# An encoder of two layers on one core: VectorE's additions first in a slot, weight differences and factor ends moved, keys turned a head later

## The chip, the core and the metric

One core of a Trainium2 chip runs the whole program in one launch. The metric is the device time of that launch in microseconds. Five engines work side by side, each through its own list of instructions in order, and meet at semaphores: TensorE (PE in the rows; PEld is its weight load), VectorE (DVE), ScalarE (ACT), GpSimd (POOL), and SyncE (SP), which issues the DMAs.

## The reference

`x` has 1024 tokens of 1024 features in float32. Two layers follow, each `x <- x + W_out(mixer(u) * silu(g))` with `[u, g] = RMSNorm(x) W_in`. The first mixes by pooling over four windows; the change doesn't touch it. The second is attention in three groups of eight heads, a query seeing 64 keys on either side at a distance of 1, 4 or 16 tokens; the groups are merged by their softmax denominators:

```python
for g, (window, dil) in enumerate(ATT_GROUPS):          # ((128, 1), (512, 4), (2048, 16))
    q = rotary(rms_norm(qkv[:, :, g, 0], q_norm[g]), pos, ROPE_DIM, ROPE_THETA)
    k = rotary(rms_norm(qkv[:, :, g, 1], k_norm[g]), pos, ROPE_DIM, ROPE_THETA)
    o, lse = dilated_window_attention(q, k, qkv[:, :, g, 2], dil, window // (2 * dil))
    outs.append(o); lses.append(lse)
weights = jax.nn.softmax(jnp.stack(lses, axis=0), axis=0)
o = jnp.einsum('gbsh,gbshe->bshe', weights, jnp.stack(outs, axis=0))
y = o.reshape(B, S, ATT_WIDTH) * jax.nn.silu(gate)
return y @ w_out
```

## The kernel before

Products are float32, made of three passes each over a rounded high part and the difference to it (the low part): `three`, lines 1183 to 1185. So every weight is split before use: ScalarE writes the high part and VectorE the difference.

The last stage, which alone the change touches, begins at about 1365 us, when all queries, keys, values and gates lie in DRAM. It is written as one loop over steps and slots on each of TensorE, VectorE and ScalarE. There are six chunks, each one group of four heads (half of the heads), in the order of `CHUNKS`, and a chunk has eight blocks of 128 queries. Step t = 8 c + b is block b of chunk c, so t runs from 0 to 47, and 8 steps of pure output work follow. A step has four slots, one for each head: slot n = 4 t + h, below (t, h). Steps 32 to 39 are chunk 4 (the group at distance 4), steps 40 to 47 chunk 5 (the third group, with only 128 keys to a block, so that its slots are shorter).

In a slot TensorE turns the softmax weights of three slots ago (line 1478), makes scores (1470), and multiplies the turned weights of four slots ago with the values (1498). VectorE copies turned weights out of PSUM (`take_pt`, line 2150, tile `pt`) and masks the new scores with their maximum (`row_max`, 2141, tile `pp`); a maximum also lets TensorE have the scores' bank again. ScalarE takes the exponentials (2655). Once a step queries of the next step and keys of the next chunk are turned by four transposes each (1428) into bank 2 and copied out by ScalarE (2599 and 2647). Bank 2 holds one thing at a time: a turning waits until the one before it has been copied out.

Beside that, 16 output rows m (two halves of 8 blocks) are merged, gated, turned and projected, each some steps after its heads are done: `merge_step(m)` is 34 + m for the first half, 36 + m for the second, and `row_at(t, lag)` names the row whose merge step lies `lag` before t. For a row:

- factors: from the maxima and sums of the three groups VectorE takes differences (`factor_terms`, 2159 to 2162), ScalarE exponentials (2675), VectorE the normalised weights (`factors`, 2170 to 2176: three products, two sums, a reciprocal, a product; below the factor end). `FACTORS` names the steps: 32 for the whole first half, 42, 44, 46 and 48 for two rows of the second each.
- merge: for rows 0 to 11 GpSimd multiplies the third group by its factor (1166), VectorE the other two (`merge`, 2189), and GpSimd then adds them (1171, twice) and multiplies by the gate (1174). Rows 12 to 15 are merged by ScalarE and VectorE.
- one step later the row is turned into bank 2 (`turn_gated`), ScalarE copies the high part (2682), VectorE writes the low part (`y_low`, 2210).
- two steps later two half products of 12 matmuls (`project_out`, slots 0 and 2; for rows 6 and 7 spread over steps 42 to 45) go to one PSUM bank, and VectorE adds each to the residual (`add_rows`, line 2219, tile `xb`, called `both` in the rows). A half product waits for the addition of the one before it.

The second half of `w_out` is split in the same loop: `out_high` on ScalarE and `out_low` (2225) on VectorE, 16 parts, of which parts 8 to 15 lie in steps 40 to 45; the raw parts come in four loads per half (`OUT_LOADS`), each waiting for differences that free its place.

What sets the order is the order of the calls in the three loops, the small tables beside them (`FACTORS`, `OUT_SPLITS`, `OUT_LOADS`), and the waits. No scheduler moves anything.

Of the kernel before, what the change touches and what calls it, by code (L numbers as in the profile page):

```python
# [37 lines left out]
def encoder_program(nc, x, pool_norm, pool_w_in, pool_w_group, pool_scale, pool_w_out, att_norm, att_w_in,  # L38
# [10 lines left out]
    HALF = 4  # L49
# [85 lines left out]
    with ctx:  # L135
# [381 lines left out]
        def row_at(t, lag):  # L517
# [7 lines left out]
        STAT_LOADS = {TB + 4: (0, 0), 2 * TB + 4: (0, 1), 3 * TB + 4: (1, 0), 5 * TB + 1: (1, 1)}  # L525
        OUT_SPLITS = {HALF * (8 + v) + 3: v for v in range(2 * HALF)}
        OUT_SPLITS.update({HALF * t + h: 2 * HALF + v for v, (t, h) in enumerate(
            ((40, 3), (41, 1), (41, 3), (42, 1), (43, 1), (43, 3), (44, 1), (44, 3)))})
        OUT_LOADS = {2: (0,), 3: (1,), 10: (2,), 12: (3,), 14: (4,), 16: (5,), 42: (6,), 43: (7,)}

# [29 lines left out]
        def projected(t, h):  # L560

            if (t, h) in SPREAD:
                return SPREAD[t, h]
            m = row_at(t, 2)
            return (m, h // 2) if h in (0, 2) and m is not None and m not in SPREAD_ROWS else None
# [615 lines left out]
        def _(pe):  # L1181
# [356 lines left out]
            for n in range(HALF * END):  # L1538
# [11 lines left out]
                if h == 0 and t + 1 < NSTEP:  # L1550
                    turn_queries(t + 1)
                if h == 2 and t + TB < NSTEP:
                    turn_keys(t // TB + 1, t % TB)
# [3 lines left out]
        def _(dve):  # L1557
# [670 lines left out]
            for n in range(HALF * END):  # L2228
                t, h = n // HALF, n % HALF
                if 0 <= n - LAG < NHEAD:  # L2230
                    take_pt(n - LAG)
                if n < NHEAD:
                    row_max(n)
                if h == 0 and t in FACTORS:
                    factor_terms(*FACTORS[t])
                if projected(t, h - 1):
                    add_rows(*projected(t, h - 1))
                if h == 2 and row_at(t, 1) is not None:
                    y_low(row_at(t, 1))
                if row_at(t, 0) is not None:  # L2240
                    merge(row_at(t, 0), h)
                if h == 3 and t in FACTORS:
                    factors(*FACTORS[t])
                if n - 2 in OUT_SPLITS:
                    out_low(OUT_SPLITS[n - 2])


        @block.scalar
        def _(act):
# [454 lines left out]
            for n in range(HALF * END):  # L2704
# [13 lines left out]
                if h == 3 and 1 <= t <= NSTEP:  # L2718
                    take_u(t - 1)
                if h == 2 and t + TB < NSTEP:  # L2720
                    take_keys(t // TB + 1, t % TB)
                if n in OUT_SPLITS:
                    out_high(OUT_SPLITS[n])

# [51 lines left out]
```

## Time and profile before

| | |
|---|---|
| three runs | 1686.1, 1686.62, 1687.33 us; median 1686.62 |
| the profiled execution | 1687.58 us; its span 1685.8 us |
| TensorE busy | 1654.3 us, 98% of the span |
| VectorE, ScalarE, GpSimd busy | 1148.0, 838.8, 272.2 us |
| granted TensorE clock | 1.00 |

A row of the timeline gives the start in us from the span's start, the duration, the engine, line and operation, what is written and read, and behind it in brackets the idle time before and what ended it. A matmul's recorded end is modelled: the next often starts before it, so the time that is lost in a wait can be somewhat more than the idle time in brackets. Buffer numbers are left out, and tiles that share a place go by one name: `both` is also the residual, the gates and the first two groups' outputs, `turn` and `turnh_f` also the third group's.

### The profile page before, as it was taken

What the parts mean: (1) busy time and instruction counts of PE and PEld (TensorE: products, weight loads), DVE (VectorE), ACT (ScalarE), POOL (GpSimd) and SP (SyncE); (2) the same over time, 40 slices, a digit from 0 to 9 for tenths busy, and PEclk for the clock granted to TensorE, in tenths of its full rate; (3) what the DMA queues carried; (4) which work ended last, traced back from release to release, by engine and by line L of the source; (5) the groups of instructions that cost most, each with busy time, mean ns of one, the idle gap of its engine ahead of it and who ended that gap; (6) DMA issues with size and microseconds to landing.
All of it is one profiled execution on the core that took longest, in us unless ns stands there. A gap on an engine that the chain in (4) does not pass through costs nothing.

```text
span 1685.8 us, 23715 instructions
## 1 busy us (share of the span) xinstructions
PE 1654.3 (98%) x8256; PEld 1400.2 (83%) x8256; DVE 1148.0 (68%) x1961; ACT 838.8 (50%) x1948; POOL 272.2 (16%) x292
## 2 busy tenths in 40 slices
PE   7999999999999999999999999999999999999999
PEld 6888888878888787888888888888888889998877
DVE  5886677688975687576868357774468336666575
ACT  5443334332431463475656246573456268895453
POOL 2000000004312100141423013240023000005440
PEclk9999999999999999999999999999999999999999
DMA  5133333484511433332332414332334756767784
GB/s 190 51 118 119 120 118 100 157 308 159 175 54 47 136 105 131 124 119 82 125 113 88 146 62 161 105 115 88 125 112 139 229 173 218 248 211 230 248 263 156
DMA packets 146277, 243.12 MB, mean 144 GB/s; under 512 B 17265, under 2 KB 55153, under 8 KB 145137
## 3 DMA queue, kind: packets, MB, share of 16 engines
q1 hardware_dynamic: 141264, 224.31, 40.0%
q10 hardware_dynamic: 4896, 17.30, 2.8%
q8 instruction: 68, 1.11, 0.3%
q14 instruction: 49, 0.39, 0.1%
HBM read 161.75 MB, written 79.82 MB: 143 GB/s over the span
## 4 chain that ended last, share of the span: by engine, by line
PE 89%; DVE 5%; DMA 2%; issue 2%; ACT 2%; POOL 0%; SPq 0%; ACTq 0%; DVEq 0%
PE pair L1183 26%; PE pair L1185 25%; PE pair L1184 25%; PE pair L1498 4%; PE pair L1470 3%; PE pair L1428 3%; PE pair L1478 2%; DMA raw<-in_pool_w_group_dram 1%; PE pair L1204 0%; ACT w L2315 0%; DMA raw<-in_att_w_in_dram 0%; DVE w L1708 0%; DMA xs<-in_x_dram 0%; DMA raw<-in_pool_w_in_dram 0%; DVE w L1658 0%
## 5 line engine op out<-in xcount | busy, mean ns | idle before, releaser
L1183 PE MATMUL pair<-w,turnh 128*128 128x512 f32 x640 | 249.1, 389 | 1.2 <-DVE turnl L1715 1.2
L1185 PE MATMUL pair<-w,turnl 128*128 128x512 f32 x640 | 249.0, 389 | 0.0
L1184 PE MATMUL pair<-w,turnh 128*128 128x512 f32 x640 | 249.0, 389 | 0.0
L1183 PE MATMUL pair<-w,hTh 128*128 128x512 f32 x544 | 213.9, 393 | 1.4 <-DVE xs L1664 0.7
L1185 PE MATMUL pair<-w,hTl 128*128 128x512 f32 x544 | 212.0, 390 | 0.0
L1184 PE MATMUL pair<-w,hTh 128*128 128x512 f32 x544 | 211.8, 389 | 0.0
L2574 ACT ACTIVATE both<-pair 128x512 f32<-128x512 f32 x160 | 94.2, 592 | 177.9 <-PE pair L1185 169.8
L2075 DVE TENSOR_TENSOR both<-pair,both 128x512 f32<-128x512 f32 x120 | 81.6, 687 | 111.8 <-PE pair L1185 111.4
L2585 ACT ACTIVATE dump<-both 128x128 f32<-128x128 f32 x384 | 119.4, 311 | 63.9 <-DVE both L2075 51.4
L1183 PEld LDWEIGHTS pair<-w,turnh 128*128 128x128 f32 x640 | 120.1, 188 | 26.5 <-DVE turnl L1715 1.7
L1185 PEld LDWEIGHTS pair<-w,turnl 128*128 128x128 f32 x640 | 120.1, 188 | 25.0
L1184 PEld LDWEIGHTS pair<-w,turnh 128*128 128x128 f32 x640 | 120.1, 188 | 24.9
L2150 DVE COPY pt<-pair 128x256 f32<-128x256 f32 (+1 forms) x192 | 72.7, 379 | 83.9 <-PE pair L1478 80.3
L1151 POOL TENSOR_SCALAR qvar<-qss 128x4 f32<-128x4 f32 x96 | 41.4, 431 | 541.5 <-ACT dump L2585 537.2
L1183 PEld LDWEIGHTS pair<-w,hTh 128*128 128x128 f32 x544 | 102.2, 188 | 22.5 <-DVE xs L1664 1.0
L1185 PEld LDWEIGHTS pair<-w,hTl 128*128 128x128 f32 x544 | 102.1, 188 | 21.5
L1184 PEld LDWEIGHTS pair<-w,hTh 128*128 128x128 f32 x544 | 102.2, 188 | 20.6
L2655 ACT ACTIVATE pp<-pp,stat 128x256 f32<-128x256 f32 (+2 forms) x192 | 86.9, 453 | 56.1 <-DVE stat L2141 54.2
L1139 POOL TENSOR_TENSOR diff<-stage,diff 128x1024 fp32r<-128x1024 f32 x12 | 42.3, 3556 | 388.4 <-ACT diff L2468 388.4
L1183 PE MATMUL pair<-hTh,w 128*128 128x512 f32 (+1 forms) x280 | 100.4, 358 | 2.7 <-DVE hTl L1746 1.9
L1156 POOL TENSOR_TENSOR qrstd<-qvar,neg_half 128x4 f32<-128x4 f32 x96 | 100.9, 1051 | 8.0
L1184 PE MATMUL pair<-hTl,w 128*128 128x512 f32 (+1 forms) x280 | 99.5, 355 | 0.0
(239 smaller groups left out, 3813.1 us busy)
## 6 DMA issues: line engine op xcount, KB each, us to landing
part_spill<-both SPq DMA_DIRECT2D x160, 256.0 KB, 3.9
both<-part_spill SPq DMA_DIRECT2D x22, 1024.0 KB, 6.3
raw_z<-in_att_w_in_dram SPq DMA_DIRECT2D x20, 1024.0 KB, 5.3
raw<-in_pool_w_in_dram SPq DMA_DIRECT2D x32, 512.0 KB, 5.6
raw<-in_att_w_in_dram SPq DMA_DIRECT2D x10, 1024.0 KB, 6.2
raw_u<-in_att_w_in_dram SPq DMA_DIRECT2D x10, 1024.0 KB, 5.8
diff_spill<-ubuf SPq DMA_DIRECT2D x16, 512.0 KB, 2.6
stage<-gate_spill SPq DMA_DIRECT2D x16, 512.0 KB, 6.1
```

Of the source, the lines that this page charges most:

```text
L1156: nc.gpsimd.tensor_tensor(qrstd[:, z % 4, :], qvar[:, z % 4, :], neg_half[:, :], ALU.pow).then_inc(a_rstd, 1)
L1183: nc.tensor.matmul(out, lh, rh, start=first, stop=False, skip_group_check=onto)
L1184: nc.tensor.matmul(out, lh, rl, start=False, stop=False, skip_group_check=onto)
L1185: return nc.tensor.matmul(out, ll, rh, start=False, stop=last, skip_group_check=onto)
L1428: last = nc.tensor.transpose(out[:, P * h:P * h + P], rows[:, P * h:P * h + P], ident[:, :])
L1470: nc.tensor.matmul(out, qT[:, b % 2, h, :], keys(c, b, h), start=True, stop=True).then_inc(s_done, 1)
L1498: last = nc.tensor.matmul(value_bank(t)[:, P * h:P * h + P], pt[:, n % 4, P * i:P * i + P], v_rows[c % 2][v // 4][:, v % 4, HD * h:HD * h ...
L2075: nc.vector.tensor_tensor(place, bank(source), place, ALU.add).then_inc(a_added, 1)
L2150: nc.vector.tensor_copy(pt[:, n % 4, 0:kn], bank(3 + n % 2)[:, 0:kn]).then_inc(pt_ready, 1)
L2574: nc.scalar.activation(place, bank(4 + p if i == 3 else p), ACT.Copy).then_inc(a_kept, 1)
L2585: nc.scalar.activation(dump[:, :], x4[:, h, :], ACT.Square, accum_out=qss[:, z % 4, h:h + 1]).then_inc(a_sq, 1)
L2655: nc.scalar.activation(pp[:, n % 4, at], pp[:, n % 4, at], ACT.Exp, bias=stat[:, c, b, 0, h:h + 1], scale=-1.0, accum_out=stat[:, c, b, 1, ...
```

## The change

In VectorE's loop the addition of a half product is called first in its slot, ahead of the copy and the maximum. The weight differences 8 to 15 no longer stand two slots behind their high parts, but in slots 0 or 2 of steps 41, 43, 44 and 45, two in a slot at first; their high parts on ScalarE come earlier, and the last two loads of the weight a step earlier. The factor ends of the sets of steps 42, 44 and 46 move from slot 3 of that step to slot 0 of the next, behind that slot's merge. From step 33 on the keys are turned, and copied by ScalarE, in slot 3 instead of slot 2.

```diff
-        OUT_SPLITS = {HALF * (8 + v) + 3: v for v in range(2 * HALF)}
-        OUT_SPLITS.update({HALF * t + h: 2 * HALF + v for v, (t, h) in enumerate(
-            ((40, 3), (41, 1), (41, 3), (42, 1), (43, 1), (43, 3), (44, 1), (44, 3)))})
-        OUT_LOADS = {2: (0,), 3: (1,), 10: (2,), 12: (3,), 14: (4,), 16: (5,), 42: (6,), 43: (7,)}
+        OUT_HIGHS = {HALF * (8 + v) + 3: v for v in range(2 * HALF)}
+        OUT_HIGHS.update({HALF * t + h: 2 * HALF + v for v, (t, h) in enumerate(
+            ((40, 0), (40, 2), (40, 3), (41, 1), (42, 2), (42, 3), (43, 1), (43, 3)))})
+        OUT_LOWS = {HALF * (8 + v) + 5: (v,) for v in range(2 * HALF)}
+        OUT_LOWS.update({HALF * 41: (8, 9), HALF * 41 + 2: (10, 11), HALF * 43: (12, 13), HALF * 44: (14,),
+                         HALF * 45: (15,)})
+        OUT_LOADS = {2: (0,), 3: (1,), 10: (2,), 12: (3,), 14: (4,), 16: (5,), 41: (6,), 42: (7,)}
+        FACTOR_ENDS = {(32, 3): 32, (43, 0): 42, (45, 0): 44, (47, 0): 46, (48, 3): 48}
+
+        def keys_head(t):
+            return 2 if t <= (NCHUNK - 2) * TB else 3
...
-                if h == 2 and t + TB < NSTEP:
+                if h == keys_head(t) and t + TB < NSTEP:
                     turn_keys(t // TB + 1, t % TB)
...
                 t, h = n // HALF, n % HALF
+                if projected(t, h - 1):
+                    add_rows(*projected(t, h - 1))
                 if 0 <= n - LAG < NHEAD:
                     take_pt(n - LAG)
                 if n < NHEAD:
                     row_max(n)
                 if h == 0 and t in FACTORS:
                     factor_terms(*FACTORS[t])
-                if projected(t, h - 1):
-                    add_rows(*projected(t, h - 1))
                 if h == 2 and row_at(t, 1) is not None:
                     y_low(row_at(t, 1))
                 if row_at(t, 0) is not None:
                     merge(row_at(t, 0), h)
-                if h == 3 and t in FACTORS:
-                    factors(*FACTORS[t])
-                if n - 2 in OUT_SPLITS:
-                    out_low(OUT_SPLITS[n - 2])
+                if (t, h) in FACTOR_ENDS:
+                    factors(*FACTORS[FACTOR_ENDS[t, h]])
+                for v in OUT_LOWS.get(n, ()):
+                    out_low(v)
...
                 if h == 3 and 1 <= t <= NSTEP:
                     take_u(t - 1)
-                if h == 2 and t + TB < NSTEP:
+                if h == keys_head(t) and t + TB < NSTEP:
                     take_keys(t // TB + 1, t % TB)
-                if n in OUT_SPLITS:
-                    out_high(OUT_SPLITS[n])
+                if n in OUT_HIGHS:
+                    out_high(OUT_HIGHS[n])
```

The changed file is seven lines longer ahead of the loops, so a line of theirs has a number higher by 7 there: the copy is 2157, the masked maximum 2148, the merge 2196, the addition 2226, the weight difference 2232, the factor end 2177 to 2183.

VectorE before, from the addition of (46, 3) to the merge of (47, 0); `both<-pair0` is the addition, the rows on `fden`, `fmin` and `fac` are the factor end of the set of step 46, `pt` the copy, `pp,stat` the masked maximum in its two parts:

```order
L2219 TENSOR_TENSOR both<-pair0,both 128x512
L2170 TENSOR_TENSOR fden<-fac,st0 128x8
L2170 TENSOR_TENSOR fden<-fac,st1 128x8
L2170 TENSOR_TENSOR fden<-fac,stat 128x8
L2172 TENSOR_TENSOR fmin<-fden 128x8
L2173 TENSOR_TENSOR fmin<-fmin,fden 128x8
L2174 RECIPROCAL fmin<-fmin 128x8
L2176 TENSOR_TENSOR fac<-fac,fmin 128x3x8
L2150 COPY pt<-pair2 128x128
L2141 ISA pp,stat<-pair2,both 128x128
L2141 ISA stat 128x1
L2189 TENSOR_TENSOR both<-both,fac 128x2x512
```

VectorE in the change, from the copy of (47, 0) to the addition of (47, 1):

```order
L2157 COPY pt<-pair2 128x128
L2148 ISA pp,stat<-pair2,both 128x128
L2148 ISA stat 128x1
L2196 TENSOR_TENSOR both<-both,fac 128x2x512
L2177 TENSOR_TENSOR fden<-fac,st0 128x8
L2177 TENSOR_TENSOR fden<-fac,st1 128x8
L2177 TENSOR_TENSOR fden<-fac,stat 128x8
L2179 TENSOR_TENSOR fmin<-fden 128x8
L2180 TENSOR_TENSOR fmin<-fmin,fden 128x8
L2181 RECIPROCAL fmin<-fmin 128x8
L2183 TENSOR_TENSOR fac<-fac,fmin 128x3x8
L2226 TENSOR_TENSOR both<-pair0,both 128x512
```

The factor end has moved from behind the addition of one slot to behind the merge of the next slot, and the addition of (47, 1) comes right behind it, ahead of that slot's copy. In (45, 0) the order is the same, with one weight difference between factor end and addition.

VectorE before, (44, 0) from the last difference of the factor terms to the merge and the two slots behind it; `turnl<-raw,turnl` is a weight difference:

```order
L2162 TENSOR_TENSOR fac<-fmin,stat 128x8
L2189 TENSOR_TENSOR both<-both,fac 128x2x512
L2150 COPY pt<-pair1 128x128
L2141 ISA pp,stat<-pair3,both 128x128
L2141 ISA stat 128x1
L2219 TENSOR_TENSOR both<-pair0,both 128x512
L2225 TENSOR_TENSOR turnl<-raw,turnl 128x512
L2150 COPY pt<-pair2 128x128
```

And in the change:

```order
L2169 TENSOR_TENSOR fac<-fmin,stat 128x8
L2196 TENSOR_TENSOR both<-both,fac 128x2x512
L2232 TENSOR_TENSOR turnl<-raw,turnl 128x512
L2226 TENSOR_TENSOR both<-pair0,both 128x512
L2157 COPY pt<-pair1 128x128
L2148 ISA pp,stat<-pair3,both 128x128
L2148 ISA stat 128x1
L2157 COPY pt<-pair2 128x128
```

The difference has moved from between addition and next copy of (44, 1) to behind the merge of (44, 0), and the addition from behind the copy and maximum of (44, 1) to ahead of them.

ScalarE before, from the query copy of step 33 to that of step 34; `pp,stat` are exponentials, `qT` queries, `turnh_f` keys, `ub` the value sums:

```order
L2599 ACTIVATE qT<-pair1,lead 128x512
L2655 ACTIVATE pp,stat<-pp,stat 128x192 x2
L2647 ACTIVATE turnh_f<-pair1,lead 128x4x128
L2655 ACTIVATE pp,stat<-pp,stat 128x192
L2669 ACTIVATE ub<-pair3 128x512
L2655 ACTIVATE pp,stat<-pp,stat 128x192
L2599 ACTIVATE qT<-pair1,lead 128x512
```

And in the change:

```order
L2606 ACTIVATE qT<-pair1,lead 128x512
L2662 ACTIVATE pp,stat<-pp,stat 128x192 x3
L2676 ACTIVATE ub<-pair3 128x512
L2654 ACTIVATE turnh_f<-pair1,lead 128x4x128
L2662 ACTIVATE pp,stat<-pp,stat 128x192
L2606 ACTIVATE qT<-pair1,lead 128x512
```

The keys' copy now stands behind the exponentials of head 3 and the copy of the value sums, with one group of exponentials between it and the next queries.

## Rows read from the trace of the kernel before

**Rows 1.** The page, chain that ended last: shares of the span by engine.

```profile
PE 89%; DVE 5%; DMA 2%; issue 2%; ACT 2%; POOL 0%; SPq 0%; ACTq 0%; DVEq 0%
```

**Rows 2.** TensorE's waits, 1340 to 1686: engine line <- releaser, us, times, longest.

```profile
PE pair L1498 <- DVE pt L2150: 2.4, 5, 1.2
...
PE pair L1183 <- DVE both L2219: 1.5, 4, 0.4
```

**Rows 3.** Timeline of TensorE, slots (33, 3), (34, 0) and (35, 2).

```profile
1523.33 0.38 PE L1478 MATMUL pair<-ident,pp 128*128 128x128 f32 x2
...
1524.32 0.38 PE L1478 MATMUL pair<-ident,pp 128*128 128x128 f32 x2
...
1534.69 0.63 PE L1428 MATMUL pair<-ident,both 128*128 128x128 f32 x4 [1.32 <-DVE hTl L2210]
```

**Rows 4.** Timeline of ScalarE, (33, 2) and (33, 3): keys, exponentials, value sums.

```profile
1523.61 0.67 ACT L2647 ACTIVATE turnh_f<-pair,lead 128x512 f32<-128x512 f32 x1
1524.58 0.45 ACT L2655 ACTIVATE pp<-pp,stat 128x192 f32<-128x192 f32 x1 [0.31 <-DVE stat L2141]
...
1525.04 0.58 ACT L2669 ACTIVATE ub<-pair 128x512 f32<-128x512 f32 x1
```

**Rows 5.** Timeline of TensorE, (41, 3) and (42, 0).

```profile
1598.67 0.27 PE L1478 MATMUL pair<-ident,pp 128*128 128x128 f32 x1
...
1599.55 0.39 PE L1498 MATMUL pair<-turn,pt 128*128 128x128 f32 x2
1600.36 0.47 PE L1183 MATMUL pair<-w,hTh 128*128 128x512 f32 x1 [0.42 <-DVE both L2219]
```

**Rows 6.** Timeline of VectorE, (41, 3): copy and addition.

```profile
1598.98 0.29 DVE L2150 COPY pt<-pair 128x128 f32<-128x128 f32 x1 [1.35 <-PE pair L1478]
...
1599.53 0.69 DVE L2219 TENSOR_TENSOR both<-pair,both 128x512 f32<-128x512 f32 x1
```

**Rows 7.** Timeline of TensorE, steps 43 to 46.

```profile
1612.41 0.49 PE L1498 MATMUL pair<-turn,pt 128*128 128x128 f32 x2 [0.19 <-DVE pt L2150]
...
1619.26 0.49 PE L1498 MATMUL pair<-turn,pt 128*128 128x128 f32 x2 [1.18 <-DVE pt L2150]
...
1620.06 0.48 PE L1183 MATMUL pair<-w,hTh 128*128 128x512 f32 x1
...
1622.88 0.60 PE L1428 MATMUL pair<-ident,both 128*128 128x128 f32 x4
...
1624.31 0.63 PE L1428 MATMUL pair<-ident,turn 128*128 128x128 f32 x4 [0.27 <-issue]
...
1627.63 0.47 PE L1183 MATMUL pair<-turnl,hTh 128*128 128x512 f32 x1
```

**Rows 8.** Timeline of VectorE, steps 44 to 47.

```profile
1617.93 1.07 DVE L2225 TENSOR_TENSOR turnl<-raw,turnl 128x512 fp32r<-128x512 f32 x1
1618.93 0.28 DVE L2150 COPY pt<-pair 128x128 f32<-128x128 f32 x1
...
1619.74 0.49 DVE L2170 TENSOR_TENSOR fden<-fac,st 128x8 f32<-128x8 f32 x2
1620.15 1.01 DVE L2170 TENSOR_TENSOR fden<-fac,stat 128x8 f32<-128x8 f32 x1
...
1637.13 0.23 DVE L2170 TENSOR_TENSOR fden<-fac,st 128x8 f32<-128x8 f32 x2
...
1638.62 1.22 DVE L2189 TENSOR_TENSOR both<-both,fac 128x1024 f32<-128x1024 f32 x1
```

**Rows 9.** Timeline of GpSimd, steps 45 and 47.

```profile
1620.09 1.04 POOL L1166 TENSOR_TENSOR turn<-turn,fac 128x512 f32<-128x512 f32 x1
...
1639.92 2.64 POOL L1171 TENSOR_TENSOR turn<-turn,both 128x512 f32<-128x512 f32 x2 [3.77 <-DVE both L2189]
```

**Rows 10.** Timeline of GpSimd in the first layer.

```profile
500.99 13.85 POOL L1139 TENSOR_TENSOR diff<-stage,diff 128x1024 fp32r<-128x1024 f32 x4 [24.60 <-ACT diff L2468]
```

**Rows 11.** Timeline of VectorE in the first layer.

```profile
501.15 1.22 DVE L1575 TENSOR_TENSOR w<-raw_u,w 128x1024 fp32r<-128x1024 f32 x1
```

## The prediction

> **What bounds the kernel now.** First the chain that ended last: 89% of it is TensorE [rows 1]. A gain can come only from the stretches in which TensorE waits. So next the list of its waits from 1340 us on: VectorE's copies of turned weights `pt` (2.4 us in 5 waits) and its additions to `xb` (1.5 us in 4) [rows 2] are the largest, all of them after 1515 us, where steps 32 to 55 run and where alone the change moves anything. The timeline then gives each wait its place, with VectorE, ScalarE and GpSimd read beside it. Below, (t, h) is slot h of step t; "row m" is a block of output rows, not a row of a view; E is the moment at which TensorE has issued a half product; "released" means that TensorE starts.
>
> Both spans are one profiled execution: 1685.8 us of instructions, 1687.58 us as timed, so 1.8 us lie around it. The median of three runs is 1686.62 us, 0.96 us lower. The sum is made in microseconds of difference and added to the median.
>
> **Keys a head later (steps 33 to 39).** TensorE idles 1.32 us at (35, 2), before the keys are turned, since bank 2 is held by the turned row 0 until VectorE's `y_low` [rows 3]. A head is 0.99 us (1523.33 to 1524.32 [rows 3]); one more head ahead of the keys takes nearly all of that wait. Against it: at (33, 3) and (34, 3) ScalarE's copy of the keys now stands behind the exponentials and the copy of the value sums, 0.46, 0.58 and 0.67 us long, where it stood behind the exponentials of head 2 alone [rows 4]. The exponentials of head 3 start 1.25 us after that slot's first transposes (1523.33 to 1524.58 [rows 3, 4]); with each record ending about 0.1 after the next can start, the keys are copied 1.25 + 0.45 + 0.48 + 0.67 = 2.85 us after them. TensorE wants bank 2 for the next queries after a head, four transposes (about 0.44) and another head, 2.4 us. That is a new wait of about 0.45 us, twice; from (35, 3) on a half product lies between and hides it. Net: -1.3 + 0.9 = **-0.4 us** (ends: -1.3 if ScalarE is quicker, +0.5 if the second head brings nothing).
>
> **Additions first.** At (42, 0) a slot of three matmul groups begins at E = 1598.67 and the half product starts at 1600.36, E + 1.69, having waited for the addition [rows 5], which VectorE began only at 1599.53 behind copy and maximum [rows 6]. In the new order the addition starts at about E + 0.2 (the copy stands 0.31 behind a transpose of 0.11 [rows 5, 6]) and blocks VectorE for 0.61 (0.69 less the overlap of 0.08 that rows 8 show). The copy follows at E + 0.81, and a copy releases TensorE 0.33 after its start (1618.93 to 1619.26 [rows 7, 8]): E + 1.14, and with the value matmuls of about 0.2 the half product starts at E + 1.35. The wait is not gone, it has turned from the addition to the copy, and 0.33 us are gained instead of the 0.6 that one would read off the list. Four such places, (41, 0), (42, 0), (47, 0), (48, 0): -1.2. At (48, 2), where no scores are left and slots are short, the same late copy costs about 0.25. In steps 36 to 39 slots are 0.99 long and both orders fit: nothing. Sum **-0.95 us** (ends: -2.2 with no copy late, +0.3 if each late copy costs as much as it brings).
>
> **Weight differences and factor ends.** At (44, 1) a weight difference of 1.07 us stands before the copy at 1618.93, and TensorE idles 1.18 us, in all some 1.3 [rows 7, 8]. In the new order nothing stands there: **-1.3**. In (42, 1) to (43, 0) a difference leaves as well, but `y_low` stays and the copy behind it is late in any case: **-0.25**. In (43, 0) two differences now follow the factor end; the second meets GpSimd's first multiplication of row 8 and the addition comes some 0.5 late, of which little is covered: so the wait at 1612.41 (0.19, in all some 0.35 [rows 7]) stays: **0**.
>
> What VectorE does in a slot with a half product is hidden while it ends within 3.0 us of its start: 2.82 (1620.06 to 1622.88 [rows 7]) and 0.2. In (45, 0) stand a merge of 1.14, factor ends of 1.1 (1637.13 to 1638.62 less a copy and a maximum of 0.4 [rows 8]) and a difference of 0.6, from 0.3 on: 3.15. By durations alone that fits. But both merges with a factor end behind them, (45, 0) and (47, 0), are what GpSimd waits for: 0.08 us after a merge ends (1638.62 + 1.22) its two additions begin, 2.64 us [rows 8, 9], then its multiplication by the gate, which I put at one addition's 1.3: 4.1 us in one go. In the trace a small VectorE product of two SBUF tensors that meets a GpSimd instruction waits for its end: the third denominator took 1.01 us from 1620.15, ending with GpSimd's 1620.09 + 1.04, where it takes about 0.16 alone; two that stood ready at 1619.74 passed in the gap before it [rows 8, 9]. The factor end is five dependent steps of that kind.
>
> The Trainium skill has this as a rule ("SBUF — State Buffer", section "SBUF: two separate sides"): VectorE with two SBUF inputs and GpSimd hold one pair of ports as an exclusive lock, for the whole instruction, and whichever starts first keeps it. By it every step in a gap would be as in my sum; the trace agrees at 1620, but not everywhere: beside four GpSimd subtractions of 13.85 us in all [rows 10] VectorE's subtraction of two SBUF tensors took its 1.22 us undisturbed [rows 11].
>
> (47, 0): merge ends 2.8 us after the E before it, 1.45 after the half product's start. Two steps per gap: the factor end is done 3.0 us later instead of 1.1, at 4.5, so the addition is 1.5 late. The copy it holds up has 0.2 to spare (no queries are turned there): **+1.3**. One step per gap: 4.2 later, +2.6. No meeting: 0.
>
> (45, 0): GpSimd is still at row 8. Its merge ends 2.4 after the half product of (44, 0), difference 14 goes first (0.45), then 4.1: the gate product ends 7.0 after, and as this step is 5.5 long now, 1.4 into (45, 0). So the merge of row 9 waits till 1.3 and ends at 2.4; GpSimd's waiting first multiplication (1.04 [rows 9]) goes to 3.4, the denominators follow, the additions and the gate of row 9 hold the rest until 7.4, difference 15 until 8.0. The addition starts 5.0 late. Covered are 1.1 us: the turning of row 8 waits for the query copy until 1.43 after the product (1622.88 to 1624.31 [rows 7]) and takes 0.46, heads 0.33, so the copy is wanted at 2.2 and could be there at 1.14. 3.9 remain, and `y_low`, whose ScalarE half waits behind the exponentials of that late slot, delays the next copy by 1.3 more. The half product of (46, 0) then starts 2.82 + 2.2 + 3.9 + 0.3 + 0.9 + 1.3 = 11.4 after that of (45, 0), against 7.57 now (1620.06 to 1627.63 [rows 7]): **+3.9**. Without the meeting it would be 6.7: -0.85. I take the upper end, by the nearest row, 1620.15.
>
> **Loads, SyncE.** The two last weight loads are a step earlier; SyncE stands at them until the differences of (41, 0) and (41, 2), and the loads of row 8's operands behind them still have over two steps of some 10 us each. Nothing.
>
> **Sum:** -0.4 - 0.95 - 0.25 - 1.3 + 1.3 + 3.9 = +2.3 us: **1688.9 us** (1689.9 for an execution like the profiled one).
>
> **Rivals.**
> 1. VectorE and GpSimd do not hold each other up in (45, 0) and (47, 0). For it rows 10 and 11, and that GpSimd's start is rough; against it row 1620.15. Then -0.4 - 0.95 - 0.25 - 1.3 - 0.85 - 0.35 (at 1612.41) = -4.1: 1682.5 us, faster.
> 2. They meet, but VectorE gets two steps into each gap and GpSimd's row 8 is done before (45, 0): lateness there 2.2 instead of 5.0, +1.2, and +0.6 in (47, 0): -1.1 in all, 1685.5 us.
> 3. Slower: one step passes in each gap wherever they meet, the pair in (43, 0) included. That starts when GpSimd's next addition takes its turn before VectorE's dependent step is issued, which the short pause between its two additions allows. +1.3 in (47, 0) and +0.6 in (43, 0) on top: +4.2, 1690.8 us.
>
> **Numbers.** Forecast case 0.40, rivals 0.28, 0.16 and 0.16. Against no change a measurement here tells 0.2%, 3.4 us: below 1683.2 lies most of rival 1 (0.25), above 1690.0 most of rival 3 and a quarter of the forecast case (0.23), between them 0.52. The range, 1681.8 to 1691.4, holds rivals 1 and 3 with some 0.7 us around them; the likeliest case's own is 1687.5 to 1690.3.
>
> **What would show it.** Right: in the new trace the factor products behind the merges of (45, 0) and (47, 0) take over 1 us each beside GpSimd's additions, the addition behind them is several microseconds late, and TensorE waits there for `pt` in one wait of 2 us or more; the wait of 1.18 at (44, 1) and that of 1.32 before the keys are gone; waits for additions have become shorter waits for copies. Wrong: factor ends of 1.1 us in both slots; then rival 1 holds. If the queries of steps 34 and 35 start without a wait, the keys' term is -1.3.

## The result, and the profile after

The changed kernel takes 1690.63 us (median of 11 runs, 1689.22 to 1692.0), the kernel before 1686.8 (11 runs, 1686.05 to 1687.83): the ratio is 1.0022, 95% interval 1.0015 to 1.003, so 3.8 us slower. The forecast was 1688.9 us, 2.3 more than the median shown then.

The chain that ended last is TensorE's in 88% (89% in [rows 1]); what it waits for has changed. TensorE's waits of the changed kernel from 1340 us on, columns as in [rows 2]; lines behind the new tables stand 7 higher (1498 is 1505, 1470 is 1477, 1183 is 1190):

```profile
PE pair L1505 <- DVE pt L2157: 4.5, 7, 2.6
PE pair L1435 <- issue: 2.2, 10, 0.3
PE pair L1477 <- issue: 1.6, 2, 1.4
PE pair L1477 <- ACT both L2581: 0.7, 1, 0.7
PE pair L1435 <- ACT turnh_f L2654: 0.7, 2, 0.3
```

The waits for additions are gone, those for copies grew from 2.4 to 4.5 us, one of 2.6 among them, and two kinds are new: for the keys (0.7) and, under "issue", one of 1.4. The ten short waits of the turnings (L1435, 2.2 in all) stood there before too, with the same sum. The timeline of TensorE in the changed kernel gives them their places: first scores of step 32, queries of steps 34 and 35, scores of (40, 0), half products and values of steps 45 to 47, in order: half product of (45, 0), values in (45, 2), half product of (46, 0), the turning behind it, half product of (46, 2), values in (47, 2):

```profile
1514.53 0.56 PE L1477 MATMUL pair<-turn,qT 128*128 128x192 f32 x2 [0.16 <-issue]
1524.76 0.65 PE L1435 MATMUL pair<-ident,both 128*128 128x128 f32 x4 [0.34 <-ACT turnh_f L2654]
1530.15 0.66 PE L1435 MATMUL pair<-ident,both 128*128 128x128 f32 x4 [0.34 <-ACT turnh_f L2654]
...
1579.74 0.46 PE L1477 MATMUL pair<-turnh_f,qT 128*128 128x128 f32 x2 [1.43 <-issue]
...
1617.67 0.47 PE L1190 MATMUL pair<-w,hTh 128*128 128x512 f32 x1
1625.52 0.80 PE L1505 MATMUL pair<-turnh_f,pt 128*128 128x128 f32 x2 [2.61 <-DVE pt L2157]
1628.17 0.77 PE L1190 MATMUL pair<-turnl,hTh 128*128 128x512 f32 x1
1632.65 0.60 PE L1435 MATMUL pair<-ident,both 128*128 128x128 f32 x4
1635.02 0.47 PE L1190 MATMUL pair<-turnl,hTh 128*128 128x512 f32 x1
...
1644.34 0.49 PE L1505 MATMUL pair<-turnh_f,pt 128*128 128x128 f32 x2 [0.69 <-DVE pt L2157]
```

Up to the first scores of step 32 both kernels issue the same instructions, and still executions differ there by up to 1.5 us (1514.28 to 1515.81 in the fourteen traces; in the trace of before the row stands at 1515.57). So stretches are counted from that row, from half product to half product:

| stretch | forecast | changed kernel | what stands there |
|---|---|---|---|
| to (36, 0) | -0.4 | -0.46 | 21.48 to 21.02: wait of 1.32 gone, two of 0.34 new |
| to the half product of (39, 2) | 0 | -0.15 | |
| to (40, 0) | 0 | **+1.52** | the wait of 1.43 |
| to (44, 0) | -0.85 | -0.82 | additions first at (41, 0), (42, 0), -0.24 each; the rest -0.34 |
| to (45, 0) | -1.3 | -1.44 | wait of 1.18 at (44, 1) gone |
| to (46, 0) | +3.9 | **+2.93** | 7.57 to 10.50: the wait of 2.61 |
| to (46, 2) | 0 | **+1.66** | 5.19 to 6.85: half the clock |
| to (47, 0) | -0.3 | -0.25 | |
| to (47, 2) | +1.3 | +0.83 | the wait of 0.69 |
| to (48, 0) | -0.3 | -0.20 | |
| to (48, 2) | +0.25 | +0.44 | late copy |
| to the end | 0 | +0.04 | |
| sum | +2.3 | +4.1 | medians: +3.8 |

What held up the addition in (45, 0). VectorE in the changed kernel: merge, three denominators, two sums, reciprocal, factor product, difference, addition, copy:

```profile
1618.06 2.31 DVE L2196 TENSOR_TENSOR both<-both,fac 128x1024 f32<-128x1024 f32 x1
1620.29 1.07 DVE L2177 TENSOR_TENSOR fden<-fac,st 128x8 f32<-128x8 f32 x2
1621.29 0.15 DVE L2177 TENSOR_TENSOR fden<-fac,stat 128x8 f32<-128x8 f32 x1
1621.48 1.22 DVE L2179 TENSOR_TENSOR fmin<-fden 128x8 f32<-128x8 f32 x1
1622.73 0.17 DVE L2180 TENSOR_TENSOR fmin<-fmin,fden 128x8 f32<-128x8 f32 x1
1622.93 0.20 DVE L2181 RECIPROCAL fmin<-fmin 128x8 f32<-128x8 f32 x1
1623.17 0.90 DVE L2183 TENSOR_TENSOR fac<-fac,fmin 128x24 f32<-128x24 f32 x1
1623.99 0.68 DVE L2232 TENSOR_TENSOR turnl<-raw,turnl 128x512 fp32r<-128x512 f32 x1
1624.59 0.68 DVE L2226 TENSOR_TENSOR both<-pair,both 128x512 f32<-128x512 f32 x1
1625.19 0.27 DVE L2157 COPY pt<-pair 128x128 f32<-128x128 f32 x1
```

And GpSimd beside it: row 8's gate product, row 9's multiplication, its two additions, its gate product:

```profile
1617.99 1.30 POOL L1181 TENSOR_TENSOR turn<-turn,both 128x512 f32<-128x512 f32 x1
1619.24 2.02 POOL L1173 TENSOR_TENSOR turn<-turn,fac 128x512 f32<-128x512 f32 x1
1621.41 2.62 POOL L1178 TENSOR_TENSOR turn<-turn,both 128x512 f32<-128x512 f32 x2
1624.11 1.69 POOL L1181 TENSOR_TENSOR turn<-turn,both 128x512 f32<-128x512 f32 x1
```

Lay one list beside the other. The merge takes 2.31 instead of the 1.22 of [rows 8]: it gets its turn when the gate product ends, at 1619.29. GpSimd's multiplication has then to wait for the merge (2.02 instead of 1.04). The denominators end with that multiplication (1621.26), the first sum with the first addition, the factor product with the second. Between, in the first two pauses, one and two short steps pass at 0.15 to 0.2; in the third the weight difference passes at 0.68. Three steps are held behind the merge, and the addition starts 6.92 us after the half product.

The granted clock of the changed kernel, in half microseconds (columns: stretch, its length, busy time and count of PE, PEld, DVE, ACT, POOL, PEclk, DMA share, GB/s):

```profile
1624.00:1624.50 0.50, 0.00 (x0) 0.00 (x0) 0.50 (x2) 0.00 (x0) 0.42 (x2) 1.00 1.01 381
1624.50:1625.00 0.50, 0.00 (x0) 0.00 (x0) 0.50 (x2) 0.00 (x0) 0.50 (x1) 0.90 0.66 242
1625.00:1625.50 0.50, 0.00 (x0) 0.00 (x0) 0.50 (x3) 0.00 (x0) 0.50 (x1) 0.50 0.15 57
...
1631.50:1632.00 0.50, 0.50 (x4) 0.36 (x3) 0.00 (x0) 0.00 (x0) 0.42 (x2) 0.77 0.05 20
1632.00:1632.50 0.50, 0.50 (x4) 0.42 (x3) 0.00 (x0) 0.00 (x0) 0.50 (x1) 1.00 0.06 25
```

While TensorE stands still the clock falls to 0.50 (1.2 instead of 2.4 GHz) and stays there for nearly 7 us, over the heads behind the wait and most of the half product of (46, 0), which takes 4.48 us (1628.17 to 1632.65) where one takes 2.82 in [rows 7]. In the trace of before the clock stays at 1.00 from 1340 us to the last matmul.

And the wait at (40, 0), which the profile puts under "issue". ScalarE in the changed kernel, slot (39, 3): exponentials, copy of the value sums, keys:

```profile
1578.03 0.45 ACT L2662 ACTIVATE pp<-pp,stat 128x192 f32<-128x192 f32 x1 [3.49 <-DVE stat L2148]
1578.49 0.58 ACT L2676 ACTIVATE ub<-pair 128x512 f32<-128x512 f32 x1
1578.96 0.68 ACT L2654 ACTIVATE turnh_f<-pair,lead 128x512 f32<-128x512 f32 x1
```

The copy ends at 1579.64, the scores start at 1579.74. The first scores of a chunk need all eight blocks of its keys (`kt_copied`, TB * (c + 1)), and the eighth is now turned one head before them instead of two, with the same list on ScalarE that made the two waits of 0.34. The label "issue" hides that; the runs e1 and e12 below show it.

### The profile page after: what moved, and what is told of

The parts are those of the page before. It is cut to its first block, busy times and chain, and to the rows that moved or that the text cites. A ratio compares the mean times of both kernels' runs of the same rounds, so it can differ in the third digit from the quotient of the medians.

```text
span 1688.8 us, 23715 instructions
## 1 busy us (share of the span) xinstructions
PE 1656.1 (98%) x8256; PEld 1402.2 (83%) x8256; DVE 1152.0 (68%) x1961; ACT 837.3 (50%) x1948; POOL 275.3 (16%) x292
## 4 chain that ended last, share of the span: by engine, by line
PE 88%; DVE 6%; ACT 2%; issue 2%; DMA 1%; POOL 0%; SPq 0%; ACTq 0%; DVEq 0%
PE pair L1190 25%; PE pair L1192 25%; PE pair L1191 25%; PE pair L1505 4%; PE pair L1477 3%; PE pair L1435 3%; PE pair L1485 2%; DMA raw<-in_pool_w_group_dram 1%; PE pair L1211 0%; ACT w L2322 0%; DVE w L1715 0%; DMA xs<-in_x_dram 0%; DMA raw<-in_pool_w_in_dram 0%; DVE xs L1671 0%; DVE w L1665 0%
```

## The experiments

Theory after reading the two traces: (M) VectorE's small products of SBUF tensors are held by GpSimd's instructions, in (45, 0) above all; (C) the wait that this makes costs TensorE its clock; (K) the last keys, a head later, are late for (40, 0). Rivals: VectorE's list is too long by durations alone, another part of the change is late, the clock falls for another reason. An interval of a ratio is some 0.0017 wide here, 2.9 us; so verdicts rest on stretches of the traces, with the medians beside them. The kernel before was timed again with each group, 33 executions each: medians 1686.85 us (e1 to e4), 1687.10 (e5 to e8) and 1687.16 (e9 to e12), and the ratios are to these. "Trace" is the time from the first scores of step 32 to the last stretch, less that of before (the changed kernel: +4.1).

**GpSimd's work on rows 8 to 11 made short (e9).** The instructions stay, but most of that part of the computation is left out.

```diff
+                if m >= TB:
+                    y4 = y4[:, :, 0:8]
...
+                n = HALF * HD if m < TB else 32
+                y = y[:, 0:n]
```

> The changed kernel with GpSimd's work on rows 8 to 11 cut to 32 of 512 columns (its multiplication to 8 columns of each head, its two additions and its gate product to the first 32): most of that part of the computation is left out. VectorE's, ScalarE's and TensorE's instructions are all there, in the changed order, the factor ends behind the merges too. Theory M: what makes the addition of (45, 0) late is waiting for GpSimd's instructions, as part of the merge (for the gate) and step by step in the factor end. Then the slot (45, 0) is merge 1.2, factor end 1.1, difference 0.7, addition 0.7, the wait of 2.6 at (45, 2) shrinks below 0.6, (45, 0) to (46, 0) takes 6.7 to 7.3 us instead of 10.5, the clock stays at its upper level, and (47, 0) to (47, 2) is 4.45 again: 1690.6 - 3.5 - 1.66 - 0.8 = about 1684.7 us. Rival D: the list of VectorE is too long for the slot by durations alone; a wait of over 1.5 us stays there: 1688 us or more.

Measured: 1684.39 us, ratio 0.9984 [0.9976, 0.9993], trace -2.3. VectorE in (45, 0), same instructions, same order (merge, denominators, first sum, factor product, difference, addition):

```profile
1617.78 1.22 DVE L2200 TENSOR_TENSOR both<-both,fac 128x1024 f32<-128x1024 f32 x1
1618.92 0.24 DVE L2181 TENSOR_TENSOR fden<-fac,st 128x8 f32<-128x8 f32 x2
...
1619.27 0.17 DVE L2183 TENSOR_TENSOR fmin<-fden 128x8 f32<-128x8 f32 x1
...
1619.97 0.18 DVE L2187 TENSOR_TENSOR fac<-fac,fmin 128x24 f32<-128x24 f32 x1
1620.08 0.68 DVE L2236 TENSOR_TENSOR turnl<-raw,turnl 128x512 fp32r<-128x512 f32 x1
1620.68 0.68 DVE L2230 TENSOR_TENSOR both<-pair,both 128x512 f32<-128x512 f32 x1
```

The factor end takes 1.2 us instead of 3.8, the addition starts 3.29 us after the half product (1617.39) instead of 6.92, no wait over 0.3 us is left in the slots up to (46, 0), and (45, 0) to (46, 0) is 6.82 us: near the 6.7 that the prediction gave for no meeting. The clock stays at 1.00. M is shown, and the list is not too long by itself.

**The wait filled with matmuls (e10).**

```diff
-                nc.tensor.matmul(out, qT[:, b % 2, h, :], keys(c, b, h), ...).then_inc(s_done, 1)
+                for i in range(11 if n == HALF * 45 + 2 else 1):
+                    last = nc.tensor.matmul(out, qT[:, b % 2, h, :], keys(c, b, h), ...)
+                last.then_inc(s_done, 1)
```

> The changed kernel with one matmul of scores, that of (45, 2), issued eleven times over instead of once: the same values, put just where TensorE waits 2.6 us, some 0.22 us each, 2.2 us in all; VectorE reads that bank later than that anyway. Theory C: the clock falls to half its speed at 1625 us because TensorE has stood still in the wait. Then it stays at its upper level here, the half product of (46, 0) takes 2.85 us instead of 4.48 and the heads before it are as quick as elsewhere: (46, 0) to (46, 2) is 5.2 us, (45, 0) to (46, 0) about 9.7, some 2.5 us less in all: 1688.1 us with more work in it. Rival: the clock falls for another reason (GpSimd, DMA, the end of a long run): the same 1690.6 us, or up to 0.5 more.

Measured: 1689.16 us, ratio 1.0012 [1.0003, 1.0021], trace +2.2. TensorE, the filled scores and the values behind them:

```profile
1623.40 2.62 PE L1478 MATMUL pair<-turnh_f,qT 128*128 128x128 f32 x22
1626.42 0.49 PE L1507 MATMUL pair<-turnh_f,pt 128*128 128x128 f32 x2 [0.40 <-DVE pt L2159]
```

and its clock over the same time (columns as above):

```profile
1620.00:1625.00 5.00, 4.73 (x36) 4.25 (x35) 4.86 (x9) 0.69 (x1) 4.70 (x5) 1.00 0.96 249
1625.00:1630.00 5.00, 3.75 (x27) 3.22 (x26) 4.04 (x20) 2.62 (x10) 2.69 (x2) 1.00 0.80 248
```

VectorE is as late as before, but the clock stays at 1.00, (46, 0) to (46, 2) takes 5.21 us instead of 6.85, and the kernel is 1.5 us faster by the medians, 1.8 by their distance to the kernel before, 1.9 in the traces, with ten more products in it. C is shown: the clock fell because TensorE stood still, and in the profiled execution that cost 1.9 us. Of the expected gain in (45, 0) to (46, 0) only 0.2 came (10.29): the heads there wait for copies at either clock.

**The keys.** Those of step 39 alone back in head 2 (e1); and the keys alone on the kernel before (e12):

```diff
-            return 2 if t <= (NCHUNK - 2) * TB else 3
+            return 2 if t <= (NCHUNK - 2) * TB or t == (NCHUNK - 1) * TB - 1 else 3
```

> The changed kernel with one number different: the keys turned in step 39 come in head 2 again, those of steps 33 to 38 stay in head 3. Theory K: in the changed kernel the scores of (40, 0) wait 1.43 us for ScalarE's copy of the very last keys of the chunk, because one head instead of two now lies between turning and use; that eats the 1.5 us which the later keys won at (35, 2). Then the wait at (40, 0) is gone here, half products from step 40 on start 1.5 us earlier than in the changed kernel, and the time is 1690.6 - 1.5 = 1689.1 us. Rival: the wait only changes its place, since ScalarE's exponentials are late there whatever is turned; then a wait of over 1 us stands at step 39 or 40 under another name, and the time stays at 1690.6 us.

```diff
-                if h == 2 and t + TB < NSTEP:
+                if h == (3 if t > 32 else 2) and t + TB < NSTEP:
```

> The kernel before with the keys alone moved as in the change, to head 3 in steps 33 to 39. The prediction's term: -0.4, 1686.4 us. What the changed kernel's trace suggests, counted from the first scores of step 32: half a microsecond won at (35, 2) net of two waits of 0.34, then 1.5 lost at (40, 0) in the wait for ScalarE's copy of the last keys: +1.0, about 1688 us. Rival: the loss at (40, 0) is caused by the additions or by the first weight differences, which the change also puts near there; then (40, 0) comes without a wait and the time is 1686.4 us.

Measured: 1689.12 us for the first, 1.5 below the changed kernel as expected (ratio to before 1.0012 [1.0003, 1.0021], trace +1.3). Its scores of (40, 0) start without a wait, and the stretch to (40, 0) is 5.07 us instead of 6.76. Its clock still falls, in a wait of 2.65, but is back sooner; that is 1.0 of the 2.8 us between the two traces. The second: 1687.12 us, ratio 1.0001 [0.9992, 1.001], trace +0.6; its scores of (40, 0):

```profile
1580.05 0.46 PE L1470 MATMUL pair<-turnh_f,qT 128*128 128x128 f32 x2 [1.15 <-issue]
```

To (36, 0) it wins 0.45, as in the changed kernel, and loses 1.21 at (40, 0). So the wait belongs to the keys alone, not to additions or differences. The median can't tell +0.6 from nothing; the two traces agree on where it lies.

**Factor ends elsewhere.** In front of the half product as before (e2, only the table differs), and ahead of the merge (e3):

```diff
-        FACTOR_ENDS = {(32, 3): 32, (43, 0): 42, (45, 0): 44, (47, 0): 46, (48, 3): 48}
+        FACTOR_ENDS = {(32, 3): 32, (42, 3): 42, (44, 3): 44, (46, 3): 46, (48, 3): 48}
```

> The changed kernel with the factor ends back in slots (42, 3), (44, 3) and (46, 3), in front of a half product instead of behind a merge. Theory M (the factor end behind the merge meets GpSimd, TensorE then idles 2.6 us and loses half its clock for 6.7 us): both go, the half product of (46, 0) starts 7 to 8 us after that of (45, 0) instead of 10.5, the next one 5.2 after it instead of 6.85, and (47, 0) to (47, 2) takes 4.5 instead of 5.3; 4.6 + 0.8 less in all, about 1685.2 us, below the kernel before. Rival D: it is the weight difference in (45, 0), or the addition put first, that is late; then the wait of over 2 us stays at (45, 1) or (45, 2), the clock still falls, and the time stays within 1 us of 1690.6.

```diff
+                if (t, h) in FACTOR_ENDS:
+                    factors(*FACTORS[FACTOR_ENDS[t, h]])
                 if row_at(t, 0) is not None:
                     merge(row_at(t, 0), h)
-                if (t, h) in FACTOR_ENDS:
-                    factors(*FACTORS[FACTOR_ENDS[t, h]])
```

> The changed kernel with the factor end called ahead of the merge in its slot, in (45, 0) and (47, 0); nothing else changes. GpSimd starts its two additions when the merge ends, so the factor end can no longer meet the additions of its own row. Theory M: in (47, 0) the factor end takes about 1.1 us and the wait of 0.69 there goes; in (45, 0) it still meets the gate product of row 8 (until 1619.3 in the changed kernel) but nothing later, so the addition comes 1 to 2 us earlier, TensorE waits about 1 us, and its clock stays at the upper level: 1690.6 - 1.6 - 1.9 - 0.8 = about 1686.3 us. Rival: VectorE needs the same time in the slot whichever comes first (durations alone): within 0.5 us of 1690.6. Other rival: the later merge pushes GpSimd and the turning of row 9 back by as much as is won; then a wait of a transpose for GpSimd appears and the time is 1689 to 1691.

Measured: 1686.09 us (0.9995 [0.9986, 1.0003], trace -0.7) and 1686.44 us (0.9999 [0.999, 1.0008], trace -0.5). In both (46, 0) to (46, 2) is 5.2 us and (47, 0) to (47, 2) 4.3, the clock stays up, and (45, 0) to (46, 0) is 8.35 and 8.54: less than 10.50, more than the 7.57 of before. The place of the factor ends is worth some 4.5 us of the change, but they still meet GpSimd in either place.

**Additions alone (e4), differences alone (e7)**, each on the kernel before:

```diff
+                if projected(t, h - 1):
+                    add_rows(*projected(t, h - 1))
                 if 0 <= n - LAG < NHEAD:
                     take_pt(n - LAG)
```

> The kernel before with one part of the change, VectorE's additions first in a slot; keys, factor ends and weight differences are as before. The prediction's term: four places win 0.33 us each and (48, 2) loses 0.25, so -0.95: 1685.9 us. What the changed kernel's starts of half products suggest: 0.24 at (41, 0) and (42, 0), 0.25 and 0.20 at steps 47 and 48, less 0.44 at (48, 2): -0.5, so 1686.3 us. Rival: each addition is taken out of TensorE's way whole, 0.6 us at four places: 1684.5 us.

The differences' edit is the change's own tables `OUT_HIGHS`, `OUT_LOWS` and `OUT_LOADS`, with the rest as before.

> The kernel before with only the weight differences (with their first halves and loads) at the changed kernel's places; additions, factor ends and keys as before. The prediction's terms: -1.3 at (44, 1), -0.25 in (42, 1) to (43, 0): 1685.3 us. Theory M, after the additions alone, where (45, 0) came 0.98 us earlier and (46, 0) not at all: the wait of 1.18 at (44, 1) goes here too, but the factor end at (44, 3) then meets GpSimd's gate product and the next multiplication, one step for each, and gives 0.7 to 1.0 back: 1686.1 to 1686.4 us. Rival: the differences hide nothing and cost nothing, 1686.85 us with the wait at (44, 1) still there.

Measured: additions 1685.56 us (0.9992 [0.9983, 1.0001]), trace -1.6; differences 1686.73 us (0.9996 [0.9987, 1.0005]), trace -1.1. The additions do win 0.24 to 0.26 at (41, 0) and (42, 0), as in the changed kernel, and 0.45 to (44, 0), where the prediction gave nothing. What had not been expected: they also take the wait at (44, 1), since there the addition stood between copy and difference too; (45, 0) comes 0.98 earlier. That is given back whole in the next stretch (8.54 instead of 7.57), where the factor end of (44, 3) now meets the gate product and then the multiplication, the first two steps below ending with them. VectorE, then GpSimd, in the kernel with the additions alone:

```profile
1618.21 1.18 DVE L2172 TENSOR_TENSOR fmin<-fden 128x8 f32<-128x8 f32 x1
1619.43 0.97 DVE L2173 TENSOR_TENSOR fmin<-fmin,fden 128x8 f32<-128x8 f32 x1
1620.43 0.20 DVE L2174 RECIPROCAL fmin<-fmin 128x8 f32<-128x8 f32 x1
```

```profile
1618.08 1.29 POOL L1174 TENSOR_TENSOR turn<-turn,both 128x512 f32<-128x512 f32 x1
1619.33 1.04 POOL L1166 TENSOR_TENSOR turn<-turn,fac 128x512 f32<-128x512 f32 x1
```

The differences alone win 1.00 at (44, 1); the median shows 0.4 of it, within its interval. The 0.7 to 1.0 us that they were expected to give back did not come (7.61), though GpSimd holds two steps of the factor end there as well: it is done 2.8 us after the half product, 2.9 with the additions alone. With the additions alone a weight difference of 0.68 us stands right behind it, with the differences moved it does not; that this decides is not shown.

**Versions without the late keys and without the meeting.** Keys in head 3 in steps 35 to 38 only; factor sets of three rows, so that an end stands at (43, 3), where GpSimd is idle; on the additions alone (e5 with the keys, e6 with both), and on the changed kernel (e8), with its factor ends back at slot 3:

```diff
+            return 3 if t in (35, 36, 37, 38) else 2
...
-        FACTORS = {32: (0, 0, TB), 42: (1, 0, 2), 44: (1, 2, 2), 46: (1, 4, 2), 48: (1, 6, 2)}
+        FACTORS = {32: (0, 0, TB), 43: (1, 0, 3), 46: (1, 3, 3), 48: (1, 6, 2)}
```

> The kernel before with the additions first (as in the run before this, 1685.56 us) and the keys turned in head 3 in steps 35 to 38 only; steps 33, 34 and 39 keep head 2. Theory K: the head between turning and use is what the keys need, and it hurts only where ScalarE's list is long. Then the wait of 1.32 us at (35, 2) goes (1.5 us as the changed kernel's half products show), the two new waits of 0.34 us at (34, 0) and (35, 0) do not come, and none comes at (40, 0): -1.5 against the additions alone, 1684.1 us, or down to 1683.4 if the 1.5 was already net of the two waits. Rival: bank 2 stays taken somewhere in steps 33 to 39 whatever is moved, and a wait of about 1 us comes back at another step: 1685.3 to 1685.6 us.

> The kernel of e5 with one more edit: the factors of rows 8 to 15 are made in sets of three, three and two rows instead of four sets of two, so that one factor end stands at (43, 3), where GpSimd has been idle for 6 us, none at (44, 3), and the next at (46, 3). Theory M: what is slow in a factor end is the meeting with GpSimd and nothing else. Then the end at (43, 3) takes about 1.1 us, no VectorE step of these sizes takes 1 us or more between (43, 0) and (46, 0), and (44, 0) to (46, 0) shrinks from 14.4 us (the additions alone, and before) by 1 to 1.8: about 1682.3 us if e5 is 1683.7. Rival G: GpSimd's own chain (4.1 us behind each merge, then the turning of the row) sets the half product of (46, 0), whatever VectorE does: 14.4 us stays, and the time is that of e5 within 0.4 us.

> The changed kernel with the keys of step 35 to 38 alone in head 3, the factor sets of three, and their ends at (43, 3) and (46, 3): additions, weight differences and keys of the change without the meeting and without the late last keys. From the run with the ends in slot 3 (1686.09): the wait at (40, 0) gone, -1.5; the two of 0.34 gone, up to -0.7; the meeting at (44, 3) gone, -1 to -1.8: 1682.2 to 1683.6 us. Against e6 this tells what the weight differences are worth once nothing is given back: by their term -0.3 to -1.5 less than e6; by the rival, that the additions put first had already taken the wait at (44, 1), the same as e6 within 0.4 us.

Measured: 1684.40 us for additions and keys (0.9984 [0.9975, 0.9992], trace -2.4), the same 1684.40 with the sets of three (0.9984 [0.9975, 0.9993], trace -3.0), 1683.76 for all parts (0.998 [0.9971, 0.9989], trace -3.3). The keys so placed win 1.0 to (36, 0), 0.33 us of the old wait stays, and none comes at (34, 0), (35, 0) or (40, 0). In the second the factor end at (43, 3) takes 1.2 us, but (44, 0) to (46, 0) shrinks by 0.5 only (14.41 to 13.89), less than the 1 to 1.8 expected, and the median does not move, as rival G had it. VectorE's merges of rows 8 and 9 there:

```profile
1612.50 1.66 DVE L2192 TENSOR_TENSOR both<-both,fac 128x1024 f32<-128x1024 f32 x1
...
1618.07 1.91 DVE L2192 TENSOR_TENSOR both<-both,fac 128x1024 f32<-128x1024 f32 x1
```

They take 1.66 and 1.91 instead of 1.22: with the factor end gone, merges and differences meet GpSimd instead. So the factor end is not all that meets GpSimd.

One more, the last weight difference of e8 moved to (44, 3) (e11):

> The kernel of e8 with the last weight difference in (44, 3) instead of (45, 0). In e8 the merge of row 9 waits in (45, 0) for GpSimd's gate product until 1617.93 us, and the difference behind it takes 1.52 us beside GpSimd's multiplication and holds up the addition. In (44, 3) it should lie inside that wait. If so the addition comes about 1 us earlier, the wait of 0.85 us before (46, 0) shrinks, and the time is 1682.9 us (e8 at 1683.76 less 0.9). Rival: at (44, 3) it meets the gate product in the same way, the copy at (45, 0) comes late, and nothing is won: 1683.8 us.

1683.75 us, ratio 0.9979 [0.997, 0.9988]: by the median nothing won, by the trace 0.5 ((45, 0) to (46, 0) 6.85 instead of 7.48). Too little to tell in time; but 6.85 with GpSimd's work whole is what e9 had with it short (6.82), which speaks against rival G in that stretch. Both are some 3.4 us faster than the kernel before and 6.9 than the changed one.

## Why the prediction was right or wrong

The sign, the largest place and its mechanism came out as forecast. The time is 1.7 us above the forecast, by terms that were missing and mis-sized and that partly cancel; that it still lies inside the range is in part luck. It lies 0.3 us above the range of the likeliest case, and above 1690.0, to which the prediction gave 0.23.

- **Keys**: -0.4 was right where it was worked out (-0.46, [rows 3, 4]): the wait of 1.32 gone, two new ones of 0.34 (forecast 0.45). The step that failed is "from (35, 3) on a half product lies between and hides it": that holds for the next queries, which want bank 2, not for the scores of (40, 0), which want the keys themselves. The same ScalarE list, 2.85 us by the prediction's own sum, stood one head from its user there: +1.52, with the keys alone +1.21.
- **Additions first**: -0.95 forecast (four times 0.33 is 1.3, not the 1.2 of the sum, so its own figures give -1.1); at the places named -0.24, -0.24, -0.25, -0.20 and +0.44, so -0.5. The wait turned from addition to copy as said, by 0.24 instead of 0.33 each.
- **(44, 1)**: -1.3 forecast for the difference that leaves, -1.44 measured. That the order of the additions alone takes most of the same wait was not seen: it wins 0.98 there, the differences alone 1.00, both together 1.44. So what each part wins alone can't be added up.
- **(45, 0)**: the meeting is real, and rival 1 falls: with GpSimd's instructions short the stretch is 6.82 us, with them whole 10.50; 11.4 was forecast. Mis-sized was the count of steps held. The prediction let the gate product of row 9 hold the difference until 8.0 us; it passed in the pause before it (1623.99), and GpSimd waited instead (1.69 for 1.30). TensorE's wait was 2.61, not 3.9, and the second delay of 1.3 by `y_low` shows as 0.85 once the clock is held up.
- **(47, 0)**: +1.3 forecast, +0.83 measured. Only the first sum and the factor product are held, by GpSimd's two additions (from 1640.78); the second sum and the reciprocal pass between them, two steps in the pause, as taken there:

```profile
1640.97 1.15 DVE L2179 TENSOR_TENSOR fmin<-fden 128x8 f32<-128x8 f32 x1
...
1642.59 0.91 DVE L2183 TENSOR_TENSOR fac<-fac,fmin 128x24 f32<-128x24 f32 x1
```

- **Rivals 2 and 3**: rival 3's 1690.8 us is the number nearest to the measured one, but its steps did not come: (47, 0) lost 0.83 and not 2.6, and the stretch to (44, 0), where it puts the meeting in (43, 0) at +0.6, got shorter. Rival 2 needs row 8 done before (45, 0); its gate product ends 1.6 us into it.
- **The clock**: no term at all. The forecast had a wait of over 2 us in TensorE and priced it at its own length; it cost 1.9 us more behind it. That is about the difference between 1688.9 and the time measured; the late keys (+1.5) and the smaller hold-up in (45, 0) and (47, 0) (-1.4) about balance, by luck.

The Trainium skill's rule ("SBUF — State Buffer", section "SBUF: two separate sides"), an exclusive lock for a whole instruction, was cited beside a row that agreed and one that did not [rows 8 to 11]. The last stage agrees: each held step ends with a GpSimd instruction, and the merge's 2.31 and the multiplication's 2.02 show both engines blocked in turn. Rows 10 and 11 need not speak against it: the four subtractions of 1024 columns took GpSimd 3.46 us each, an addition of 512 columns takes it 1.3, so there GpSimd may have been the one that waited. No run here shows it. On the clock, the Trainium skill ("TensorE: Matmul & The Clock Gate", section "Part 1: The HAM clock gate") says that an idle TensorE falls back to 1.2 GHz; this case's trace agrees (0.50 from 1624.9 us), and the page would have given the missing term its name.

## What to carry over

Price a wait of TensorE at its length only while the clock survives it: here 1.43 us cost itself, and 2.6 us cost more behind it, 1.9 in one execution and less in another. Before a short chain of VectorE steps on SBUF is put behind the instruction that GpSimd waits for, count the GpSimd instructions that it releases: here its multiplication and its two additions held one step each, the gate product none. And when a copy is moved later, look for every user of what it writes, at the boundaries of the loops above all, not only for the next user of the bank it frees.

## What the runs showed of the hardware

- VectorE and GpSimd held each other up, not VectorE alone: merge 2.31 for 1.22, multiplication 2.02 for 1.04, gate product 1.69 for 1.30. VectorE's addition in (45, 0), which reads PSUM, passed beside GpSimd's gate product at 0.68.
- Waits of 1.32 and 1.43 us left the granted clock at 1.00. In waits of 2.61 (changed kernel) and 2.65 us (e1) it fell to 0.50, in e1 0.6 us after TensorE had begun again (1623.58, then 1624.2). There it came back after 3.4 us, in the changed kernel after 6.8; so the same wait cost (46, 0) to (46, 2) 0.66 us in one execution and 1.66 in the other. Why the way back differs, these runs don't show. The clock of e1, columns as above:

```profile
1624.00:1624.50 0.50, 0.50 (x6) 0.50 (x5) 0.14 (x2) 0.50 (x3) 0.50 (x1) 0.70 0.13 49
...
1627.50:1628.00 0.50, 0.50 (x3) 0.37 (x3) 0.50 (x1) 0.00 (x0) 0.00 (x0) 0.89 1.07 377
```

- The wider spread of the changed kernel's times, 2.8 us against 1.8, goes with the clock. Its four executions with a mean granted clock of 0.999 took 1689.22 to 1690.15 us, the seven with 0.998 took 1690.22 to 1692.0. One execution of e3 also shows 0.999 (1688.43 us, the slowest of its eleven), though the profiled one has no wait over 0.9 us; what happened in it, no trace shows.
